# The sum of squares over the partitions, on GpSimd instead of TensorE, in a gated hybrid decoder block

### Which function is being tuned?

```
h = rms_norm(x, norm_mix_g)            # x * rsqrt(mean(x*x) + 1e-6) * gain
u, v, q, f, i, g, gate_a, gate_b = split(h @ w_in)
a = gelu(u) * (w_s LN(gelu(v)) + b_s)  # causal, chunks of 128
y_a = a @ w_branch_a
o = hgrn2(q, f, i, lb)                 # gated linear recurrence, 8 heads, chunks of 64
y_b = (rms_norm_head(o) * silu(g)) @ w_branch_b
x = x + (sigmoid(gate_a) * y_a + sigmoid(gate_b) * y_b) @ w_out
x = x + swiglu(rms_norm(x, norm_ffn_g))
out = rms_norm(x, norm_final_g)
```

### Which lines change?

The sum over the partitions is made by one GpSimd instruction, `partition_all_reduce`, from `ssq` into `squares1`, issued after the eighth tile of squares was added. The products with ones, the matrix of ones in the product's type and the split of `ssq` go. VectorE's mean reads `squares1` where it read PSUM. The waits for the PSUM bank that stood before the products move to the first transposition of keys, which wrote that bank next.

```diff
-        ssq_lo, ssq_hi = overlay(("ssq_lo", [P, T], F32R), ("ssq_hi", [P, T], F32R))
-        (ones_r,) = overlay(("ones_r", [P, P], F32R))
@@ gpsimd
+            pool.wait_ge(ssq_step, KC - 1)
+            nc.gpsimd.partition_all_reduce(squares1[:], ssq[:], P, bass.bass_isa.ReduceOp.add).then_inc(row_done, 1)
 
             pool.wait_ge(row_step, 4)
             pool.dma_start(rms_row, inv_rms[0:1, :]).then_inc(row_stored, 16)
@@ scalar
             square_x(KC - 1)
-            nc.scalar.copy(ones_r[:], ones[:])
-            act.wait_ge(ssq_step, KC - 1)
-            nc.scalar.copy(ssq_hi[:], ssq[:]).then_inc(ssq_hi_ready, 1)
@@ vector
                 dve.wait_ge(row_done, 1)
-                nc.vector.tensor_scalar(rms_ve[:], ps_a[:], 1.0 / D, EPS, ALU.mult, ALU.add).then_inc(row_step, 1)
+                nc.vector.tensor_scalar(rms_ve[:], squares1[:], 1.0 / D, EPS, ALU.mult, ALU.add).then_inc(row_step, 1)
@@ vector
             dve.wait_ge(ssq_step, KC - 1)
-            dve.wait_ge(ssq_hi_ready, 1)
-            nc.vector.tensor_tensor(ssq_lo[:], ssq[:], f32(ssq_hi[:]), ALU.subtract).then_inc(ssq_lo_ready, 1)
@@ tensor
-            def sum_squares():
-                pe.wait_ge(const_ready, 4)
-                pe.wait_ge(ssq_hi_ready, 1)
-                pe.wait_ge(ssq_lo_ready, 1)
-                wait_v_read(0, 2)
-                wait_v_read(0, 3)
-                for b in range(2):
-                    nc.tensor.matmul(halved(ps_a, b), ones_r[:], halved(ssq_hi, b), start=True, stop=False)
-                for b in range(2):
-                    last = nc.tensor.matmul(halved(ps_a, b), ones_r[:], halved(ssq_lo, b), start=False, stop=True)
-                last.then_inc(row_done, 1)
 
             def turn_keys(h):
                 pe.wait_ge(k_ready, h + 1)
 
                 if h == 0:
-                    pe.wait_ge(row_step, 1)
+                    wait_v_read(0, 2)
+                    wait_v_read(0, 3)
@@ tensor, the list of steps
-                if at == ("F0", 1):
-                    sum_squares()
-                elif at == ("q", 2):
+                if at == ("q", 2):
                     turn_keys(0)
```

More of the change, by code:

```diff
@@ L383, in build @@
             sem("h_hi_ready"), sem("h_lo_ready"), sem("sq_ready"), sem("ssq_step"))
-        ssq_hi_ready, ssq_lo_ready = sem("ssq_hi_ready"), sem("ssq_lo_ready")
         root_step, root_guess = sem("root_step"), sem("root_guess")
```

### What does the profiler show before the change?

One profiled execution on the slowest core, in us unless ns is written; L12 is line 12 of the kernel. 1 busy time (PEld: TensorE's weight loads), 2 busy tenths in 40 slices (PEclk: granted clock), 3 DMA queues, 4 the chain that ended last, 5 costly groups with the idle time before them and its releaser, 6 DMA issues.

```text
span 413.1 us, 5034 instructions; the slowest of 8 cores (410.8 to 413.1 us)
## 1 busy us (share of the span) xinstructions
PE 404.5 (98%) x1930; PEld 337.0 (82%) x1930; DVE 306.1 (74%) x335; ACT 244.2 (59%) x278; POOL 8.7 (2%) x24
## 2 busy tenths in 40 slices
PE   8899999999999999999999999999999999999993
PEld 8688888888888888888888888889878888888882
DVE  3697356776869937789797445474889999888893
ACT  4883233445467825785645235354778898777762
POOL 2000002100000001000000000001000000000000
PEclk9999999999999999999999999999999999999998
DMA  6991115565657528766674054589999999999931
GB/s 167 313 324 62 51 52 154 173 197 189 217 192 243 165 72 207 274 212 202 188 217 158 2 203 154 203 234 327 322 319 333 307 342 337 330 330 325 344 122 51
DMA packets 25287, 88.96 MB, mean 215 GB/s; under 512 B 2992, under 2 KB 3376, under 8 KB 25264
## 3 DMA queue, kind: packets, MB, share of 16 engines
q1 hardware_dynamic: 24048, 85.27, 63.4%
q0 software_dynamic: 928, 3.15, 3.1%
q10 hardware_dynamic: 288, 0.22, 0.2%
HBM read 88.10 MB, written 0.53 MB: 215 GB/s over the span
## 4 chain that ended last, share of the span: by engine, by line
PE 94%; DMA 2%; DVE 1%; ACT 1%; SPq 1%; issue 0%; DVEq 0%
PE proj L1575 15%; PE proj L1577 15%; PE proj L1580 15%; PE proj L1521 6%; PE proj L1523 6%; PE proj L1527 6%; PE proj L1440 3%; PE proj L1436 3%; PE ps_b L1625 3%; PE proj L1437 3%; DMA raw<-x_t 2%; PE ps_a L1437 2%; PE ps_b L1436 2%; PE ps_a L1436 2%; PE ps_a L1440 2%; PE ps_b L1437 2%
## 5 line engine op out<-in xcount | busy, mean ns | idle before, releaser
L573 ACT CAST w_hi<-raw 128x1024 fp32r<-128x1024 f32 x76 | 79.2, 1047 | 83.0 <-PE proj L1580 42.5
L871 DVE TENSOR_TENSOR w_lo<-raw,w_hi 128x1024 fp32r<-128x1024 f32 x76 | 92.1, 1221 | 40.1 <-ACT w_hi L573 39.7
L871 DVE TENSOR_TENSOR late_split<-late_raw,late_split 128x1024 fp32r<-128x1024 f32 x29 | 35.1, 1219 | 3.6 <-ACT late_split L573 3.6
L1521 PE MATMUL proj<-h_hi,w_hi 128*128 128x512 f32 x112 | 35.4, 397 | 0.0
L1523 PE MATMUL proj<-h_lo,w_hi 128*128 128x512 f32 x112 | 34.6, 390 | 0.0
L1527 PE MATMUL proj<-h_hi,w_lo 128*128 128x512 f32 x112 | 34.5, 389 | 0.0
L573 ACT CAST late_split<-late_raw 128x1024 fp32r<-128x1024 f32 x29 | 30.2, 1052 | 4.7 <-DMA late_raw<-w_stream 4.3
L1575 PE MATMUL proj<-w_hi,h_hi 128*128 128x512 f32 x96 | 30.0, 393 | 0.0
L1577 PE MATMUL proj<-w_hi,h_lo 128*128 128x512 f32 x96 | 29.6, 389 | 0.0
L1580 PE MATMUL proj<-w_lo,h_hi 128*128 128x512 f32 x96 | 29.6, 389 | 0.0
L871 DVE TENSOR_TENSOR late_split<-late_raw,w_hi 128x1024 fp32r<-128x1024 f32 x19 | 23.2, 1219 | 4.4 <-ACT w_hi L573 4.3
(11 more groups left out here) (332 smaller groups left out, 826.3 us busy)
## 6 DMA issues: line engine op xcount, KB each, us to landing
raw<-w_stream SPq DMA_DIRECT2D x97, 512.0 KB, 5.0
late_raw<-w_stream SPq DMA_DIRECT2D x48, 512.0 KB, 11.3
x_apart<-x_t SPq DMA_DIRECT2D x4, 512.0 KB, 13.0
at_qry<-w_stream SPq DMA_DIRECT2D x4, 512.0 KB, 11.5
at_fgt<-w_stream SPq DMA_DIRECT2D x4, 512.0 KB, 12.8
raw<-x_t SPq DMA_DIRECT2D x2, 512.0 KB, 10.0
raw<-x_t SPq DMA_DIRECT2D x3, 256.0 KB, 7.3
raw<-w_stream SPq DMA_DIRECT2D x2, 256.0 KB, 4.8
```

The lines of the kernel that those rows point to most:

```text
L573: nc.scalar.copy(w_hi[h][:], raw[slot][:]).then_inc(w_hi_ready, 1)
L871: nc.vector.tensor_tensor(lo[:], src[:], f32(hi[:]), ALU.subtract).then_inc(w_lo_ready, 1)
L1521: nc.tensor.matmul(halved(out, b), hi, halved(h_hi[:, k, :], b), start=(k == 0), stop=False)
```

### What were the times without the change?

| | before |
|---|---|
| median of 3 runs | 414.61 us (414.56 to 414.67) |
| the profiled execution's own time | 414.83 us |
| span of the profile, slowest core | 413.1 us |
| PE busy | 404.5 us, 98% |
| DVE busy | 306.1 us, 74% |
| ACT busy | 244.2 us, 59% |
| POOL (GpSimd) busy | 8.7 us, 2% |
| share of PE in the chain that ended last | 94% |

### What did the forecast say?

TensorE was taken to bound the kernel where the change acts. A 27.0 us reduction less 21.4 us free gave 5.6 us of stall, less 0.93 us of products: 414.6 + 4.7 = 419.3 us, range 413.4 to 436.

### What happened to the run time?

Run time stayed within half a per cent, down by 0.17%.

The changed kernel takes 414.19 us, the kernel before beside it 414.86 us: a ratio of 0.9983 with a 95% interval of 0.9977 to 0.9989, so 0.71 us faster (0.46 to 0.95 us). That is a small gain, clear of noise, where a loss of 4.7 us was forecast. Two of the twenty runs of the changed kernel, 435.33 and 454.42 us, had cores with a lower granted clock (0.87 to 0.93) and are not in the ratio.

What follows compares the result with a forecast made beforehand.

Steps and rivals of the forecast that it cites:

- a loss of 4.7 us: Whole kernel: 5.6 us of TensorE stall less 0.93 us of products removed, so 414.6 + 4.7 = 419.3 us.
- the length of the new instruction: GpSimd's reduction on 128x1024: 15 to 40 passes of 1.09 us, likeliest 25, so 27 us, an estimate.
- the forecast stall of 5.6 us: TensorE waiting ahead of q: a 27.0 us reduction less 21.4 us of free time.
- The free time: GpSimd's reduction could start at 35.0 us and end at 56.4 us without stalling TensorE at q: 21.4 us.
- The way to the other side: The reduction ends within 21.4 us, nothing stalls, TensorE loses 0.93 us of products: 413.7 us; faster given 0.32.
- the work taken off ScalarE and VectorE: The split's copy (1.05 us) and subtraction leave engines ahead of their consumers, so they free nothing at the end.
- The very long reduction: Rival: GpSimd reduces serially over the columns, over 100 us; ending 80 us late gives some 494 us; chance 0.06.

### Why was the prediction wrong?

- **Main cause of the outcome.** The kernel is 0.71 us faster (0.46 to 0.95) because four products of 128x512, in a stretch where TensorE never idles, are gone. They were 0.93 us in the chain of the kernel before. From the start of VectorE's last copy of the values to q's first product, a stretch that holds them, every core took 0.94 us less (22.24 us instead of 23.17 to 23.18). With four dead products put back into the changed kernel, the stretch was 23.15 us instead of 22.24 us. With sixteen dead products it was 25.86 us, and the kernel took 1.0068 (1.0047 to 1.0089) times the kernel before, where 12 more than before at 0.227 us make 2.7 us or 1.0066.
- **The step that failed: the length of the new instruction.** The forecast put GpSimd's reduction at 27 us, 25 times a GpSimd pass of 1.09 us, since no row priced it. It took 7.12 us here, and 6.11 us where no VectorE instruction was under way as it started: 6 to 7 passes. Every number behind that step fell with it: the forecast stall of 5.6 us was none, and 419.3 us became 414.2 us. A select of the same shape, which stays in its partitions, says little of a reduction over them; multiplying it by a guess gave the forecast a sign that no row supported.
- **The reduction is hidden entirely.** It ran from 35.2 to 42.3 us, and VectorE came to the mean, its reader, at 53.87 us without idling. With the reduction left out of the changed kernel the stretch was 22.23 to 22.24 us, as with it; with the reduction added to the kernel before, whose products did the work, it was 23.18 to 23.19 us as before, and the ratio 1.0002 (0.9989 to 1.0015).
- **The free time was also read too short.** The forecast let the result come at 56.4 us, which gave the instruction 21.4 us. It had added up a chain from the mean to the copy of the own values as if each piece waited for the one before. In fact that copy waited for VectorE, which was at the gates of the first forget head and had 2.07 us idle ahead of that head's scaling. With four reductions in a row the mean started at 61.43 us on the core read and TensorE lost only 1.62 us: a start at 59.8 us would have been free, 3.4 us later than forecast. This error did not change the outcome, since the instruction was far shorter than either.
- **What held.** The way to the other side, with the chance of a faster kernel put at 0.32, was the right account: nothing stalls, and the kernel loses the 0.93 us of products, 0.22%. The measured gain was 0.17%, and its interval of 0.11 to 0.23% holds that. Also right was that the work taken off ScalarE and VectorE (1.05 and 1.23 us) frees nothing: with the products put back, that relief was worth at most 23.18 - 23.15 = 0.03 us, and 0.02 of it is that the four products put back took 0.91 us and not 0.93.
- **The very long reduction did not come.** The rival of a serial reduction of over 100 us, with a chance of 0.06, was out by a factor of 14 or more against the 7.12 us. The Trainium skill, GPSIMD Engine Reference, section 3.2, gives 247.7 us for `tensor_reduce` along the partitions on [128, 2048]; `partition_all_reduce` on half as many columns took 6.1 to 7.1 us here, so the one instruction's figure does not stand for the other here.

### What carries over to other kernels?

In a stretch where TensorE is always busy, a few products that serve another engine's sum cost their full time, 0.23 us for 128x512, and an idle engine can do that sum if the result is wanted late: here 7 us of GpSimd bought 0.93 us of TensorE, with some 17 us to spare (an end at 42.3 us, where 59.8 us would have been free). If the length of an instruction decides the sign of a forecast and no row prices it, the chances should be split near even and the range left wide on both sides, rather than the guess be carried on as a term. Slack is read at each engine's idle time before each link, not by adding the links up.

### What did the runs show of the hardware?

- **GpSimd's reduction and VectorE hold each other up.** A VectorE subtraction with two inputs in SBUF that started during the reduction took 5.56 us instead of 1.23 us, and 4.57 us with the reduction added to the kernel before; both ended 0.5 us ahead of the reduction's end. In turn the reduction took 7.1 us when it started about 1.1 us before such an instruction ended (at 35.22 us against 35.12 + 1.23 us), 6.60 us when it started 0.64 us before one ended (at 42.38 us against 43.02), and 6.11 us where VectorE was idle as it started, also with VectorE's copies from PSUM beside it. Those copies took 0.69 us as ever. The Trainium skill, SBUF — State Buffer, section "Who interferes with whom", says that a VectorE instruction with two SBUF inputs contends with a GpSimd instruction that reads SBUF, and that one with at most one such input, outside the two-port modes, does not; the traces agree on both. Of VectorE's two-port modes the same section says that whoever issues first gets the ports that the two engines share for the whole instruction. For the subtraction here the traces show a little less than the whole: it ended 0.5 us ahead of the reduction in all three cases (the third at 52.69 + 2.00 = 54.69 us against 55.19 us), so at its own pace of 1.23 us it would have been let on about 1.7 us before the reduction's end, an estimate. Where VectorE has no slack, the price of such a reduction was up to 5.56 - 1.23 = 4.3 us of VectorE. Here VectorE was still idle for 3.85 us ahead of its next copy.
- **GpSimd idled for 9 to 12 us at the start of each kernel with the reduction in it**: 11.37, 11.75, 11.47, 11.67 and 9.58 us before its first select on the slowest cores, 8.8 to 12.3 us over all cores. In the two kernels without the reduction that select came after 0.23 us. No row names what it waited for. The idle time stands ahead of the first select and not ahead of the reduction, and it was free because the identity and the masks are used late. A kernel that transposes early would wait for it.
- **The mean was faster out of SBUF**: 0.69 us for 128x1024 against 1.23 us out of PSUM. It saved nothing at the end, as the run with the products put back shows.
